# A decoder block on one core: token sums of a seven-product matmul in small pieces on VectorE, the sum-free products first, norm weights on GpSimd, and pair work in another order

**Profile.** One profiled execution on the slowest core, in us unless ns is written; L12 is line 12 of the kernel. 1 busy time (PEld: TensorE's weight loads), 2 busy tenths in 40 slices (PEclk: granted clock), 3 DMA queues, 4 the chain that ended last, 5 costly groups with the idle time before them and its releaser, 6 DMA issues.

```text
span 740.4 us, 11196 instructions
## 1 busy us (share of the span) xinstructions
PE 704.9 (95%) x3944; PEld 615.5 (83%) x3944; DVE 540.5 (73%) x765; ACT 349.3 (47%) x567; POOL 206.2 (28%) x180
## 2 busy tenths in 40 slices
PE   5999999999999999999999999999999995699996
PEld 4788888888888888888898899999999994488885
DVE  5428877678576566893759488888888889877677
ACT  6325534544545463242534354445444553266663
POOL 2042211122210002740250353344334409600003
PEclk9999999999999999999999999999999998799999
DMA  6349899989883214237103213312332242255663
GB/s 239 115 139 252 207 227 218 249 240 223 217 219 96 98 58 143 87 112 255 58 30 124 105 58 114 113 68 102 113 113 76 94 170 80 90 173 199 196 198 129
DMA packets 37752, 107.31 MB, mean 145 GB/s; under 512 B 4083, under 2 KB 4083, under 8 KB 37532
## 3 DMA queue, kind: packets, MB, share of 16 engines
q1 hardware_dynamic: 29708, 83.86, 33.1%
q0 software_dynamic: 8000, 23.07, 14.6%
q10 hardware_dynamic: 16, 0.02, 0.0%
HBM read 104.82 MB, written 25.19 MB: 176 GB/s over the span
## 4 chain that ended last, share of the span: by engine, by line
PE 65%; DVE 17%; issue 9%; ACT 4%; DMA 1%; POOL 1%; DVEq 1%; SPq 0%; ACTq 0%; POOLq 0%
PE bank L1544 20%; PE bank L1546 20%; PE bank L1545 20%; DVE g_lo L1371 4%; DVE s_lo L1459 2%; ACT blk_hi L844 2%; DVE w_lo L1443 2%; DVE ff_silu L1324 2%; DVE raw_pair L1377 1%; ACT ff_tanh L828 1%; PE bank L1595 1%; DVE blk_lo L1371 1%; DMA x_tok<-in_x_dram 1%; DVE g_sum L1436 1%; PE bank L1585 1%
## 5 line engine op out<-in xcount | busy, mean ns | idle before, releaser
L1544 PE MATMUL bank<-h_hi,w_hi 128*128 128x512 f32 (+1 forms) x424 | 162.0, 382 | 1.8 <-DVE h_lo L1014 1.8
L1546 PE MATMUL bank<-h_hi,w_lo 128*128 128x512 f32 (+1 forms) x424 | 160.1, 378 | 0.0
L1545 PE MATMUL bank<-h_lo,w_hi 128*128 128x512 f32 (+1 forms) x424 | 160.0, 377 | 0.0
L986 DVE TENSOR_TENSOR w_lo<-raw,w_hi 128x1024 fp32r<-128x1024 f32 x58 | 77.1, 1329 | 56.1 <-ACT w_hi L596 46.5
L1544 PEld LDWEIGHTS bank<-h_hi,w_hi 128*128 128x128 f32 x424 | 79.8, 188 | 16.1 <-issue 2.2
L1546 PEld LDWEIGHTS bank<-h_hi,w_lo 128*128 128x128 f32 x424 | 79.8, 188 | 14.9
L1545 PEld LDWEIGHTS bank<-h_lo,w_hi 128*128 128x128 f32 x424 | 79.9, 188 | 13.9
L1544 PE MATMUL bank<-w_hi,s_hi 128*128 128x512 f32 x154 | 62.7, 407 | 14.8 <-DVE s_lo L1459 14.8
L1443 DVE TENSOR_TENSOR w_lo<-raw,w_hi 128x1024 fp32r<-128x1024 f32 (+1 forms) x39 | 55.9, 1433 | 22.9 <-ACT w_hi L874 22.9
L874 ACT ACTIVATE w_hi<-raw 128x1024 fp32r<-128x1024 f32 (+1 forms) x39 | 40.9, 1048 | 55.1 <-PE bank L1546 55.1
L1545 PE MATMUL bank<-w_lo,s_hi 128*128 128x512 f32 x154 | 62.1, 403 | 0.0
(11 more groups left out here) (234 smaller groups left out, 1693.9 us busy)
## 6 DMA issues: line engine op xcount, KB each, us to landing
raw<-in_w_in_dram SPq DMA_DIRECT2D x42, 512.0 KB, 4.7
raw_pair<-in_w_ffn_in_dram SPq DMA_DIRECT2D x36, 512.0 KB, 3.6
comb<-in_w_ffn_out_dram POOLq DMA_DIRECT2D x30, 512.0 KB, 7.6
raw<-comb SPq DMA_DIRECT2D x20, 512.0 KB, 3.6
raw<-in_w_ffn_out_dram SPq DMA_DIRECT2D x15, 512.0 KB, 3.9
comb<-comb POOLq DMA_DIRECT2D x10, 512.0 KB, 5.1
raw<-in_w_branch_dram SPq DMA_DIRECT2D x8, 512.0 KB, 3.2
raw<-in_w_out_dram SPq DMA_DIRECT2D x8, 512.0 KB, 3.3
```

Of the source, the lines that this page charges most:

```text
L986: dve.tensor_tensor(dst, src_hi[0], src_hi[1], ALU.subtract).then_inc(lo_done, 1)
L1544: pe.matmul(dst, a_hi, b_hi, start=start, stop=False, skip_group_check=resumed)
L1545: pe.matmul(dst, a_hi, b_lo, start=False, stop=False, skip_group_check=resumed)
L1546: return pe.matmul(dst, a_lo, b_hi, start=False, stop=stop, skip_group_check=resumed)
```

**Old kernel.**

| What | Value |
|---|---|
| Time, median of 3 (range) | 741.84 us (739.65 to 742.28) |
| Profiled execution: time, span | 742.22 us, 740.4 us |
| Mean granted TensorE clock | 0.986 of full |
| TensorE matmul busy | 704.9 us, 95% |
| VectorE busy | 540.5 us, 73% |
| ScalarE busy | 349.3 us, 47% |
| GpSimd busy | 206.2 us, 28% |

**Task.**

```python
    x = x + rms_norm(merged @ w_out[l], post_mix_g[l])
    h = rms_norm(x, pre_ffn_g[l])
    gt, up = jnp.split(h @ w_ffn_in[l], 2, axis=-1)
    f = (jax.nn.silu(gt) * up) @ w_ffn_out[l]
    x = x + rms_norm(f, post_ffn_g[l])
```

**Patch.** The phases of the second product run in the order P1, P2, P4, P6, P7, P5, P3 instead of P1, P2, P6, P5, P7, P3, P4, with other banks; P1, P2 and P4 use f itself. GpSimd no longer makes the token sums: VectorE makes them in 24 pieces of up to two steps, one behind the splits of each unit from unit 2 on. The finished c11, c21 and c22 are multiplied by the norm weight on GpSimd instead of VectorE. Token tiles 2 and 3 are finished first, 0 and 1 last. In two units around the end of P5 TensorE does one token tile after the other. In the pairs VectorE does the end of pair n-1 after the first two low-part splits of pair n's steps, and the last weight sum and the third group of splits later.

```diff
-PH_P1, PH_P2, PH_P6, PH_P5, PH_P7, PH_P3, PH_P4 = range(7)
-DOWN_BANKS = [(0, 1), (2, 3), (0, 1), (4, 5), (0, 1), (4, 5), (0, 1)]
-DOWN_FIRST = (PH_P1, PH_P2, PH_P5)
-SUM_SPLIT = 6
+PH_P1, PH_P2, PH_P4, PH_P6, PH_P7, PH_P5, PH_P3 = range(7)
+DOWN_BANKS = [(0, 1), (2, 3), (6, 7), (0, 1), (4, 5), (0, 1), (0, 1)]
+DOWN_FIRST = (PH_P1, PH_P2, PH_P4, PH_P7)
+PIECES = (FF_HALF + 1) // 2
+SUM_S3, SUM_S2, SUM_S1, SUM_S4 = range(4)
...
+C11_MADE, C21_PART, C21_MADE, C22_MADE = 26, 28, 30, 35
...
-            pool.wait_ge(u_read, FF_TILES)
-            pool.wait_ge(prod_done, PRODUCTS * FF_PAIRS)
...
-            for m, ks in enumerate(parts):
-                pool.tensor_tensor(s3[:, ks, :], f11[:, ks, :], f21[:, ks, :], ALU.add).then_inc(f_summed, 1)
-                pool.wait_ge(f_summed, 2 * m + 1)
-                pool.tensor_tensor(s2[:, ks, :], f22[:, ks, :], s3[:, ks, :], ALU.subtract).then_inc(f_summed, 1)
...
+            pool.wait_ge(gain_full, 48)
+            for i, (c, half) in enumerate(((c11, 0), (c21, 0), (c22, 1))):
+                for t in range(2):
+                    pool.wait_ge(sq_done, 16 + 2 * i + t + 1)
+                    pool.tensor_tensor(c[:, t, :], c[:, t, :], gain[:, half * SEQ:(half + 1) * SEQ], ALU.mult)\
+                        .then_inc(c_gained, 1)
...
-            def pair_steps(n, q, more):
+            def pair_steps(n, q, more, jp_done):
 
                 x, y, z = PAIR_BANKS[q]
                 blocks_lo(n, 3, q)
                 if more:
                     blocks_lo(n + 1, 0, 1 - q)
-                    blocks_lo(n + 1, 1, 1 - q)
-                    last_weight_sum(n + 1, 1 - q)
                 else:
                     down_lo(0)
                     s_lo_part(0)
-
+                if not isinstance(n, int) or n >= 1:
+                    pair_end(n - 1, 1 - q, jp_done)
+                if more:
+                    blocks_lo(n + 1, 1, 1 - q)
                 dve.wait_ge(prod_done, n * PRODUCTS + PR_P3)
                 dve.wait_ge(part_moved, n * 3 + 3)
                 dve.tensor_tensor(g_sum[:, q, TOK_HALF:], bank[z][:, 0:TOK_HALF], g_sum[:, q, TOK_HALF:], ALU.add)
                 dve.wait_ge(prod_done, n * PRODUCTS + PR_P7)
                 dve.tensor_tensor(u22[:, q, :], bank[x][:, 0:TOK_HALF], u22[:, q, :], ALU.add).then_inc(u22_done, 1)
                 if more:
-                    blocks_lo(n + 1, 2, 1 - q)
+                    last_weight_sum(n + 1, 1 - q)
                 else:
                     down_lo(1)
                     s_lo_part(1)
                 dve.wait_ge(prod_done, n * PRODUCTS + PR_P2)
                 dve.tensor_tensor(g_sum[:, q, 0:TOK_HALF], bank[y][:, 0:TOK_HALF], g_sum[:, q, 0:TOK_HALF], ALU.add)\
                    .then_inc(g_sum_done, 1)
+                if more:
+                    blocks_lo(n + 1, 2, 1 - q)
...
+            def token_sum(m):
+
+                which, piece = divmod(m, PIECES)
+                ks = slice(2 * piece, min(2 * piece + 2, FF_HALF))
+                if which == SUM_S3:
+                    dve.tensor_tensor(s3[:, ks, :], f11[:, ks, :], f21[:, ks, :], ALU.add).then_inc(f_summed, 1)
+                elif which == SUM_S2:
+                    dve.wait_ge(f_summed, SUM_S3 * PIECES + piece + 1)
+                    dve.tensor_tensor(s2[:, ks, :], f22[:, ks, :], s3[:, ks, :], ALU.subtract).then_inc(f_summed, 1)
...
             for n in range(2, DOWN_UNITS):
                 if n == 2:
                     dve.wait_ge(prod_done, PRODUCTS * FF_PAIRS)
+                    dve.wait_ge(u_read, FF_TILES)
                 down_lo(n)
                 s_lo_part(n)
...
+                if n - 2 < 4 * PIECES:
+                    token_sum(n - 2)
+                if n == C11_MADE:
                     dve.wait_ge(p_moved, 2)
                     dve.wait_ge(unit_done, in_ring(U_DOWN) + down_done(PH_P2))
...
+                    add_product(c11, PH_P2)
...
+                if n in (turned, turned + 1):
+                    for t in range(2):
+                        if n > turned:
+                            pe.wait_ge(p_moved, 5 + t)
+                        for i, (ph, k) in steps:
+                            ins = down(n, i, ph, k, t)
```

More of the change, by code:

```diff
@@ L102, in down_split_count, with sum_count @@
     return sum(len(down_loads(m)) for m in range(n + 1))
+C11_MADE, C21_PART, C21_MADE, C22_MADE = 26, 28, 30, 35
+def sum_count(which, k, count):
+    return which * PIECES + (k + count - 1) // 2 + 1
 def down_done(ph):
@@ L272, in build @@
         part_moved, u22_done, g_sum_done = sem("part_moved"), sem("u22_done"), sem("g_sum_done")
-        y1_full, y_gained, out_ready = sem("y1_full"), sem("y_gained"), sem("out_ready")
+        u4_full, y1_full, c_gained, y_gained, out_ready = (
+            sem("u4_full"), sem("y1_full"), sem("c_gained"), sem("y_gained"), sem("out_ready"))
         comb_step = [sem("comb_step0"), sem("comb_step1")]
@@ L408, in _ @@
                       .then_inc(raw_full[u % RING], 16)
[L409 to L412, removed]
+            for m, t in enumerate((2, 3, 0, 1)):
+                for half in range(2):
+                    sp.wait_ge(out_ready, 2 * m + half + 1)
                     sp.dma_start(out[0, t * P:(t + 1) * P, half * SEQ:(half + 1) * SEQ],
@@ L548, in _ @@
                     weight_sums(i * 2 + q, q, i * 32 + 32)
-            pool.wait_ge(u_read, FF_TILES)
-            pool.wait_ge(prod_done, PRODUCTS * FF_PAIRS)
-            f11, f21 = f_even[:, :, 0:TOK_HALF], f_even[:, :, TOK_HALF:]
-            f12, f22 = f_odd[:, :, 0:TOK_HALF], f_odd[:, :, TOK_HALF:]
-            parts = (slice(0, SUM_SPLIT), slice(SUM_SPLIT, FF_HALF))
-            for m, ks in enumerate(parts):
-                pool.tensor_tensor(s3[:, ks, :], f11[:, ks, :], f21[:, ks, :], ALU.add).then_inc(f_summed, 1)
-                pool.wait_ge(f_summed, 2 * m + 1)
-                pool.tensor_tensor(s2[:, ks, :], f22[:, ks, :], s3[:, ks, :], ALU.subtract).then_inc(f_summed, 1)
[L559 to L563, removed]
+            pool.wait_ge(gain_full, 48)
[4 more added lines that the diff above has]
+                        .then_inc(c_gained, 1)
             def final_rstd(t):
@@ L877, in s_hi_part @@
                 for ph, k, i, count in down_loads(n):
-                    ks, late = slice(k, k + count), k + count > SUM_SPLIT
+                    ks = slice(k, k + count)
                     to = s_hi[:, n % RING, i:i + count, :]
@@ L885, in s_hi_part @@
                         ins = act.activation(to, f_odd[:, ks, 0:TOK_HALF], ACT.Copy)
+                    elif ph == PH_P4:
+                        ins = act.activation(to, f_odd[:, ks, TOK_HALF:], ACT.Copy)
                     elif ph == PH_P6:
-                        act.wait_ge(f_summed, 4 if late else 2)
+                        act.wait_ge(f_summed, sum_count(SUM_S2, k, count))
                         ins = act.activation(to, s2[:, ks, :], ACT.Copy)
-                    elif ph == PH_P5:
-                        act.wait_ge(f_summed, 6 if late else 5)
-                        ins = act.activation(to, s1[:, ks, :], ACT.Copy)
                     elif ph == PH_P7:
                         ins = act.activation(to, s3[:, ks, :], ACT.Copy)
-                    elif ph == PH_P3:
-                        act.wait_ge(f_summed, 8 if late else 7)
+                    elif ph == PH_P5:
+                        act.wait_ge(f_summed, sum_count(SUM_S1, k, count))
+                        ins = act.activation(to, s1[:, ks, :], ACT.Copy)
+                    else:
+                        act.wait_ge(f_summed, sum_count(SUM_S4, k, count))
                         ins = act.activation(to, s4[:, ks, :], ACT.Copy, scale=-1.0)
-                    else:
-                        ins = act.activation(to, f_odd[:, ks, TOK_HALF:], ACT.Copy, scale=-1.0)
                     ins.then_inc(s_hi_done, 1)
@@ L959, in _ @@
                     for t in range(2):
[L960 to L964, removed]
+                        act.activation(c21[:, t, :], bank[DOWN_BANKS[PH_P6][t]][:, :], ACT.Copy, scale=-1.0)\
+                           .then_inc(p_moved, 1)
+                if n == C11_MADE + 1:
                     for t in range(2):
                         act.wait_ge(c_made, 1 + t)
[L967 to L972, removed]
+                        square_sum(c11[:, t, :], 46 + t, junk[:, 0:SEQ])
+                if n == C21_MADE + 1:
                     for t in range(2):
                         act.wait_ge(c_made, 5 + t)
-                        square_sum(c12[:, t, :], 48 + t, junk[:, 0:SEQ])
+                        square_sum(c21[:, t, :], 48 + t, junk[:, 0:SEQ])
+                if n == down_done(PH_P5) + 1:
+                    for t in range(2):
+                        if t == 0:
+                            act.wait_ge(u4_full, 1)
+                        else:
+                            act.wait_ge(unit_done, in_ring(U_DOWN) + down_done(PH_P5))
```

(107 more changed lines are left out.)

**Effect.** Faster: a run takes 2.8% less time than it did.

The kernel after takes 720.81 us (median of 4 runs, 719.50 to 721.28) beside 741.17 us for the kernel before on the same chip: a ratio of 0.9724, 95% interval 0.9701 to 0.9747, 20.4 us less. The profiled execution took 719.5 us, its span is 717.7 us.

The account below looks back on a forecast made before the run. At the seam between the two products TensorE was taken to be bounded by VectorE, held up beside GpSimd's token sums. Sum: 741.84 - 21.1 (seam) - 2 (pairs) + 1.5 (catching up), about 720 us, between 714 and 728.

Parts of the forecast that it names:

- The main cause: Seam between the products, 606 to 645 us: TensorE bounded by VectorE, waiting 14.8 us for token low parts beside GpSimd's sums.
- A reading that was too low: VectorE's token low parts at the seam: 2531 ns each beside GpSimd's sums, 684 ns later.
- the main term: Seam, 606 to 645 us: TensorE's 88 matmuls need about 17.9 us at the later rate instead of 39, 21.1 us less.
- Room on VectorE: From 645 to 700 us: 1.89 us per 2.71 us unit, plus a sum piece of 0.68, makes 2.57; fits, barely.
- 1.5 us lost at the start: Allowance added to the forecast time for VectorE catching up at the start with its new load of sums.
- The order of the phases: Second product: three sum-free products come first, so no sum is urgent for 33 steps.
- The pairs: TensorE's wait for the sum before its last product: at most 4.1 us to win, half taken, 2 us.
- The rival, 18 late sums for 744 us: Pairs: other order makes that sum late every pair, 18 waits of 1.2 us add 21.6, about 744; chance slower 0.03.
- The weights on GpSimd: Norm weighting moved to GpSimd falls where VectorE has slack again; the tail stays; no time counted.

**Why the prediction was right.**

The forecast was 720.0 us, between 714 and 728; measured were 720.81 us.

**The main cause, as forecast: GpSimd's token sums held up VectorE, and TensorE starved for the low parts that VectorE makes.** Before, TensorE waited 14.8 us for low parts between the two products, and each of VectorE's operations lasted about as long as a GpSimd operation beside it, 3.1 to 4.5 us instead of 0.4 to 1.2. These are rows of VectorE's timeline in the kernel before; GpSimd's sums run from 610.05 to 640.63 us:

```profile
606.70 0.69 DVE L1459 TENSOR_TENSOR s_lo<-f_even,s_hi 128x512 fp32r<-128x512 f32 x1
...
611.03 3.98 DVE L1459 TENSOR_TENSOR s_lo<-f_even,s_hi 128x512 fp32r<-128x512 f32 x1
614.92 4.52 DVE L1443 TENSOR_TENSOR w_lo<-raw,w_hi 128x1024 fp32r<-128x1024 f32 x1
...
640.84 1.21 DVE L1443 TENSOR_TENSOR w_lo<-raw,w_hi 128x1024 fp32r<-128x1024 f32 x1
641.97 0.68 DVE L1459 TENSOR_TENSOR s_lo<-f_odd,s_hi 128x512 fp32r<-128x512 f32 x1
```

Moving the sums alone to VectorE, a piece to a unit, and leaving everything else as it was, brought the kernel to 720.02 us (0.9713 of before, interval 0.9689 to 0.9737). Putting only the sums back on GpSimd, in the changed kernel, took it to 743.27 us (1.0022 of before, interval 1.0005 to 1.0038).

The Trainium skill says the same in "SBUF — State Buffer", section "SBUF: two separate sides": an operation of VectorE with two inputs in SBUF and a GpSimd operation that reads SBUF take a shared pair of ports by an exclusive lock, for the whole instruction, and do not split the bandwidth. The traces agree as far as they go, since they show the turns and not what is locked: with the sums on GpSimd in eight large operations VectorE's took 3.1 to 4.6 us, with the same sums there in 24 small ones 1.2 to 2.4 us.

**A reading that was too low.** The forecast put the low parts beside GpSimd's sums at 2531 ns each. That is the mean of five, two of which ran ahead of the sums in 0.69 us; the three beside them took 3.37 to 3.98 us. The sum of the forecast did not use the figure, so nothing in it was off for that.

**The size of the main term.** The estimate was 21.1 us, from matmuls counted in the slow stretch and the rate of the next one. By first and last matmul the second product became 20.2 us shorter, 126.1 to 105.9 us. The waits account for 13.9 us of it (14.8 before, 0.9 left). Most of the other 6.3 us is the lower clock: from 606 to 645 us the granted clock was 0.78 on average before and is 1.00 after, and in three stretches behind waits of 4.7, 2.6 and 5.9 us it was 0.50:

```profile
core 0: us, PE busy (x) PEld busy (x) DVE busy (x) ACT busy (x) POOL busy (x), PEclk, DMA share, GB/s
622.80:627.30 4.50, 4.42 (x11) 3.48 (x12) 4.50 (x2) 0.00 (x0) 4.50 (x2) 0.50 0.00 1
631.20:634.20 3.00, 3.00 (x8) 2.30 (x7) 3.00 (x1) 0.00 (x0) 3.00 (x2) 0.50 0.00 0
641.00:644.30 3.30, 3.24 (x8) 2.59 (x9) 3.30 (x4) 0.00 (x0) 0.00 (x0) 0.50 0.26 77
```

At its lower level, 1.2 GHz, the trace has a matmul every 0.43 us, at the upper, 2.4 GHz, every 0.23; some 27 matmuls at the lower rate, in these three stretches, make 5.4 us by estimate. This share was worked out from the trace and not tried alone.

**Room on VectorE.** The forecast was 2.57 us of VectorE work in a unit of 2.71 us, with 1.5 us lost at the start, where VectorE catches up. The trace after shows units of 2.34 us there (a weight low part begins at 610.38, 612.72 and 615.06 us), and TensorE did not wait at the start at all. Two things made the forecast too high: the 1.89 us from which it began contained some 0.15 us of other work (norm weights, sums of products), and a piece recorded with 0.68 us takes only 0.60 us of the engine's time, since the next operation starts before its record ends (609.78 and 610.38 us).

**The order of the phases.** The forecast named the sum-free products as part of the cause: no sum urgent for 33 steps. That step was not needed. With the old order, and the sums on VectorE with s3 and s2 in turns, there was no wait for a sum or a low part in the second product; with the new order and the sums on GpSimd the waits were back, 14.0 us.

**The pairs.** The forecast took half of 4.1 us of waits, 2 us. With the old pair order put back into the changed kernel the time was 720.77 us, beside 720.81: nothing that can be measured, though the profiled executions differ by 1.3 us in the forecast's direction. The rival, 18 late sums for 744 us, did not come: the waits fell to 2.6 us, the longest from 1.2 to 0.6.

**The weights on GpSimd.** They were said to fall where VectorE has slack. They don't quite: the last two run from 701.03 to 704.17 us, VectorE's operations beside them take 1.78 and 2.31 us, and TensorE's one remaining wait for a low part, 0.9 us, follows. The same small loss appears in every run with the weights there and in neither kernel with them on VectorE; as these two also keep the old order of phases, the cause is not shown apart from that.

So the sum came out by a large term that was right within 1 us, 21.1 us forecast and 20.2 measured. That it landed within 1 us of the time was luck in part: 2 us counted on in the pairs and not seen, and 1.5 us feared at the start that did not come, nearly cancel.

**Small pieces.** The forecast did not ask whether VectorE could have done the sums in one go. It could not: with all 24 pieces in a row at the third unit TensorE waited 11.3 us in one wait and the kernel took 733.75 us. With the same 24 pieces in a row on GpSimd it took 733.61 us. Either way about two fifths of the gain came (some 8 of 20.4 us); the sums on VectorE, one piece to a unit, gave it all. The small pieces on GpSimd, one to a unit, were not tried. By estimate each would hold VectorE for 1.0 us (23.9 / 24) in a unit with about 1.0 us to spare, where a piece on VectorE itself takes 0.60 us; so they might have given most of the gain, and no run shows that the other engine was needed for it.

**What to carry to other kernels.**

Where operations of VectorE last several times longer than the same shape elsewhere in the trace, look at what GpSimd does beside them: an engine off the critical path can hold up the one that feeds it. Compare single operations of one shape in both stretches (a mean can mix held and free ones, as the 2531 ns here did), and count the other engine's operations against the held ones. Work that goes to a busy engine should be cut to fit the spare time of each round there, here 0.6 us in rounds with about 1 us to spare; in one block of 13.5 us it starved the consumer as well. Being held up need not cost time: in the pairs, too, a VectorE operation of 1.2 us took 2.31 us beside GpSimd's weight sums, from 548.37 us on in the kernel before, yet TensorE's waits there came to 4.1 us in all from 360 us on, none of them directly for such an operation.

**What the runs showed of the hardware that was not expected.**

VectorE and GpSimd took turns one for one: eight large GpSimd operations let through eight operations of VectorE, and 24 small ones 24. A recorded duration of VectorE then contains its turn of waiting (1.77 us where the same shape takes 0.68), and GpSimd's seems to as well. The turns cost VectorE the same in all, 23.9 us, beside eight operations and beside 24; what changed was how many units of work the loss was spread over. So GpSimd's busy time says little of the loss: with the same sums in 24 small operations it was busy longer (43.5 us instead of 30.4 us), and TensorE waited less for low parts (10.0 us instead of 14.0 us).

With 14.0 us in four waits of up to 5.5 us TensorE's granted clock was 0.78 from 606 to 645 us; with 10.0 us in eleven waits of up to 2.1 us it stayed at 1.00. With the one wait of 11.3 us, behind the sums in one block on VectorE, it was 0.87.
